# A trunk of two hybrid decoder layers: four gated merges in another place of VectorE's order

## What was changed

merge(4) and merge(5) stood in the last solve step, around VectorE's masking of Y and the remainder of lru 1; merge(6) stood in chunk 0 and merge(7) in chunk 1. Now merge(4) and merge(5) stand in chunk 0 and merge(6) and merge(7) in chunk 1, each pair behind the copies of U and the remainder of the gate's weights. No other engine's order is changed.

```diff
@@ -2298,14 +2298,10 @@
                 fill = [("gate", 5), ("gate", 6), ("gate", 7), ("lru", 0), ("lru", 1)]
                 for i in range(5):
                     m = const(f"off{2 << i}").unsqueeze(1).to_broadcast([P, NQ // 2, C])
-                    if i == 4:
-                        merge(4)
                     for par in range(2):
                         dve.wait_ge(*at(s_Y, 2 * i + par + 1))
                         st.mark(tt(Y_[:, par], bank(4 + par, 8, C), m, ALU.mult), s_Ye)
                     lo_to(*fill[i], further=False)
-                    if i == 4:
-                        merge(5)
                     if i < 2:
                         lru(2 * i)
                         lru(2 * i + 1)
@@ -2330,7 +2326,8 @@
                         st.mark(v.tensor_copy(Usb[r], bank(4 + par, 2, NW, C)[r, 0]), s_Ue)
                     lo_to("gate", 8 + c, further=False)
                     if c < 2:
-                        merge(6 + c)
+                        merge(4 + 2 * c)
+                        merge(5 + 2 * c)
                     if c < NC - 1:
                         dve.wait_ge(*at(s_Sn, c + 1))
                         pcb = pC[:, :, c:c + 1].to_broadcast([P, NW, C])
```

## What the kernel has to compute

```python
gates = jax.nn.sigmoid(z_gate.reshape(bsz, seq, N_BRANCH, D_MODEL))
merged = gates[:, :, 0] * y_s5 + gates[:, :, 1] * y_lru + gates[:, :, 2] * y_rw
x = layer_norm(ALPHA * x + merged @ mix_w_out[l], ln2_g[l], ln2_b[l])
```

## Where the time went without the edit

| | |
|---|---|
| time, median of 3 (lowest to highest) | 1626.41 us (1626.16 to 1626.56) |
| profiled execution: its own time, its span | 1626.41 us, 1624.5 us |
| TensorE matmul busy | 1582.0 us (97%) |
| VectorE busy | 1246.0 us (77%) |
| ScalarE busy | 777.1 us (48%) |
| granted TensorE clock | 0.994 |
| VectorE's idle time before the first copy of U, first layer and second | 1.7 us, 1.7 us |
| VectorE's idle time before the state update of chunk 1, first layer | 4.18 us |

### Profiler output for the unedited kernel

The page is one execution under the profiler, slowest core; times in us unless marked ns, Lnnn a source line. Parts: engine busy times, 40 slices in busy tenths (PEclk is TensorE's granted clock), DMA queues, the critical chain, the costliest instruction groups (busy, mean ns, idle before and its releaser), DMA issues.

```text
span 1624.5 us, 30976 instructions
## 1 busy us (share of the span) xinstructions
PE 1582.0 (97%) x13114; PEld 1416.0 (87%) x13114; DVE 1246.0 (77%) x1611; ACT 777.1 (48%) x989; POOL 243.7 (15%) x176
## 2 busy tenths in 40 slices
PE   8999999999999999999999999999999999999997
PEld 7888889988989988888888888899899999878886
DVE  6799899768658857766688998998686678587666
ACT  4554453653354555444455555346433545454443
POOL 2024520000000302101110435100000004010101
PEclk9999999999999999999999999999999999999999
DMA  8765644433536535656676556554334465456663
GB/s 233 219 186 181 207 137 137 132 116 109 150 110 210 177 130 156 193 184 194 205 193 188 188 182 182 156 142 125 103 115 145 130 207 169 143 156 188 189 192 132
DMA packets 380914, 267.72 MB, mean 165 GB/s; under 512 B 21132, under 2 KB 361576, under 8 KB 380776
## 3 DMA queue, kind: packets, MB, share of 16 engines
q1 hardware_dynamic: 377548, 255.16, 52.1%
q10 hardware_dynamic: 3228, 10.58, 1.9%
HBM read 264.66 MB, written 1.05 MB: 164 GB/s over the span
## 4 chain that ended last, share of the span: by engine, by line
PE 81%; DVE 13%; issue 3%; ACT 2%; ACTq 1%; POOL 0%; DVEq 0%
PE bank L759 18%; PE bank L762 9%; PE bank L732 8%; PE bank L733 7%; PE bank L734 7%; PE banks4to L734 6%; PE banks4to L732 6%; PE banks4to L733 6%; PE bank L745 3%; DVE ring_lo L1765 2%; DVE small L1784 1%; PE bank L792 1%; DVE x_tok L1779 1%; PE bank L801 1%; PE bank L1323 1%
## 5 line engine op out<-in xcount | busy, mean ns | idle before, releaser
L1765 DVE TENSOR_TENSOR ring_lo<-ring_raw,ring_hi 128x1024 fp32r<-128x1024 f32 x454 | 589.3, 1303 | 202.5 <-ACT ring_hi L1368 198.1
L1368 ACT ACTIVATE ring_hi<-ring_raw 128x1024 fp32r<-128x1024 f32 x460 | 485.4, 1058 | 469.2 <-PE bank L762 205.3
L759 PE MATMUL bank<-xT,ring_hi 128*128 128x512 f32 x1344 | 335.6, 392 | 0.0
L759 PEld LDWEIGHTS bank<-xT,ring_hi 128*128 128x128 f32 x1344 | 244.2, 189 | 45.5
L732 PE MATMUL bank<-xT,ring_hi 128*128 128x256 f32 x864 | 251.5, 291 | 3.1 <-DVE ring_lo L1765 2.7
L733 PE MATMUL bank<-xT,ring_hi 128*128 128x256 f32 x864 | 244.5, 283 | 0.0
L734 PE MATMUL bank<-xT,ring_lo 128*128 128x256 f32 x864 | 244.4, 283 | 0.0
L762 PEld LDWEIGHTS bank<-xT,ring_lo 128*128 128x128 f32 x1344 | 183.4, 190 | 13.1
L762 PE MATMUL bank<-xT,ring_lo 128*128 128x256 f32 x1344 | 187.4, 282 | 0.0
L732 PEld LDWEIGHTS bank<-xT,ring_hi 128*128 128x128 f32 x864 | 165.4, 191 | 9.4 <-issue 4.4
L733 PEld LDWEIGHTS bank<-xT,ring_hi 128*128 128x128 f32 x864 | 165.6, 192 | 0.6 <-issue 0.5
(11 more groups left out here) (337 smaller groups left out, 2454.4 us busy)
## 6 DMA issues: line engine op xcount, KB each, us to landing
ring_raw<-in_w_in_dram SPq DMA_DIRECT2D x100, 512.0 KB, 3.9
ring_raw<-in_ffn_wg_dram SPq DMA_DIRECT2D x88, 512.0 KB, 3.8
ring_raw<-in_ffn_wu_dram SPq DMA_DIRECT2D x88, 512.0 KB, 3.8
ring_raw<-in_ffn_wd_dram SPq DMA_DIRECT2D x88, 512.0 KB, 3.5
ring_raw<-in_xa_wkv_dram SPq DMA_DIRECT2D x32, 512.0 KB, 3.8
ring_raw<-in_s_glu_w_dram SPq DMA_DIRECT2D x16, 512.0 KB, 3.3
ring_raw<-in_mix_w_out_dram SPq DMA_DIRECT2D x16, 512.0 KB, 4.2
ring_raw<-in_xa_wq_dram SPq DMA_DIRECT2D x16, 512.0 KB, 4.2
```

The lines of the kernel that those rows point to most:

```text
L759: mm(both, hi[:, k, :], xT_both[:, :, k, :], start=(k == 0), stop=(k == ND - 1), skip_group_check=True)
L1368: return nc.scalar.activation(o, i, func, **kw)
L1765: st.mark(tt(lo_flat(n), raw_flat(n), hi_flat(i), ALU.subtract), s_lo["dve"])
```

## Forecast, written ahead of the run

The prediction took TensorE, busy for 97% of the span, as the bound. With 0 us gained and a 3.77 us standstill in each of two layers, 1626.4 + 7.5 = 1633.9 us, range 1631.8 to 1635.6.

## On the chip

Slower: a run takes 0.76% more time than it did.

The changed kernel takes 1638.68 us in the median of 4 runs (1637.49 to 1639.29), against 1626.29 us for the kernel before, also in 4 runs; the ratio is 1.0076 with a 95% interval of 1.0058 to 1.0093. It is slower by 12.4 us. The profiled execution took 1638.32 us, with a span of 1636.5 us where the kernel before had 1624.5 us.

What follows compares the result with a forecast made beforehand.

Steps and rivals of the forecast that it cites:

- The old places of merges 4 and 5 held nothing up, so moving them gains nothing.: Last solve step: taking merge(4) and merge(5) off VectorE frees nothing that TensorE waited for; 0 us gained.
- Gate 8 waits for merge(4), which takes the old slot of merge(6), and TensorE stands still for 3.77 us a layer.: Chunk 0: merge(4) ends at 435.25, so gate 8 starts at 435.39 us, not 431.62; TensorE stands still 3.77 us.
- Nothing behind gives the wait back, and the second merge of chunk 1 fits into idle time.: Behind gate 8 all shifts with TensorE; chunk 1's second merge takes about 1.4 us of VectorE, which idles 4.18 us there.
- The sum is twice the wait, 7.5 us; a slower clock behind 3.8 us of standstill is only a small uncertainty.: Two layers: 2 x 3.77 = 7.5 us; slower clock or first matmuls behind the standstill were a small uncertainty, given no size.

## Afterwards

### Why the change cost 12 us, and why 7.5 us were predicted

The main cause: gate 8's first product in chunk 0 takes the PSUM bank that merge(4) frees, and the change put merge(4) behind two copies and a weight remainder on VectorE, which start only when TensorE has already come to that claim. TensorE stands still for 3.7 us in each of the two layers, and the standstill drops its granted clock from 1.00 to 0.50, for all 24 matmuls of the half product that follows in the first layer and for 16 in the second. The wait is worth 7.4 us and the clock 3.9 us in the profiled execution; its span is 12.0 us longer, and for the rest, under 1 us, no cause was found. The time rose from 1626.29 to 1638.68 us. With merge(4) alone put back the kernel took 1625.96 us, against 1626.15 us for the kernel before on that chip.

- *The old places of merges 4 and 5 held nothing up, so moving them gains nothing.* Right. VectorE idles 2.25 and 1.74 us in the solve step after the change, and TensorE's start of U moved by 0.01 us (431.01 to 431.00).
- *Gate 8 waits for merge(4), which takes the old slot of merge(6), and TensorE stands still for 3.77 us a layer.* Right: the wait is 3.7 us, and merge(4) ends at 435.24 us where 435.25 were forecast. TensorE follows 0.05 us behind it, at 435.29 us; the sum had taken 0.14 us for this step, which makes 0.2 us in both layers together.
- *Nothing behind gives the wait back, and the second merge of chunk 1 fits into idle time.* Right. With merge(4) put back but merges 6 and 7 together in chunk 1 the time did not move, and with the wait filled by 28 matmuls of no use the kernel still took 7.6 us longer, so no later wait absorbed it.
- *The sum is twice the wait, 7.5 us; a slower clock behind 3.8 us of standstill is only a small uncertainty.* This step failed. The prediction left the clock out of the sum, as a remark beside the range, and the term measured 2.3 us in the first layer and 1.6 us in the second. With 28 matmuls laid into the wait the granted clock stayed at 1.00 and the kernel took 1633.73 us, which is what the prediction gave for the change. So the forecast of 1633.9 us is the price of gate 8's late start alone, without the lower clock that an idle TensorE got behind it.

That such a term exists could have been read from the trace of the kernel before. Around a layer norm of its second layer TensorE idles for 3 of 8 us, in waits of at most 1.8 us each. The stretch behind it has a lower clock, and in the next it is back. Columns are the stretch, its length, busy time and instructions of PE, PEld, DVE, ACT and POOL, the granted TensorE clock, the DMA share and GB/s:

```profile
1420.00:1428.00 8.00, 5.04 (x28) 3.84 (x26) 6.71 (x15) 3.08 (x4) 2.31 (x4) 0.95 0.54 147
1428.00:1436.00 8.00, 7.13 (x49) 6.73 (x48) 7.42 (x11) 5.11 (x10) 2.99 (x2) 0.84 0.00 0
1436.00:1444.00 8.00, 8.00 (x47) 7.00 (x47) 7.30 (x9) 5.95 (x7) 0.00 (x0) 1.00 0.78 232
```

These rows show the fall and not its size here, as the waits around them differ. That no wait inside the stretch of the change was longer than 0.4 us meant that the clock there had never been tried; the places where TensorE did idle for microseconds were elsewhere in the same trace. The Trainium skill, page "TensorE: Matmul & The Clock Gate", section "HAM oscillation — how this bites in real kernels", tells of waits of TensorE behind which the next tile starts at the lower clock. The trace agrees, with 0.21 us a matmul in the changed kernel's first layer ((440.14 - 436.08) us over 19 matmuls) in place of 0.12 us. By that section's rule the change would have come out above 1633.9 us.

### What to carry to other kernels

Before an operation that frees a buffer is moved, look up who claims the buffer next, and compare the claim's time with the new end of the operation: here the place of one merge, merge(4), carried the whole loss. When such a move makes a busy TensorE stand still for microseconds, add to the wait a term for the lower clock behind it, sized from rows of the same trace in which TensorE had stood still (the granted clock by stretch), and not from its busy share, which reads full at either clock. Leaving the operation where it was avoids both costs (1626.0 us here). If the wait can't be removed, matmuls with no use laid into it kept the clock: 1633.7 us in place of 1638.7 us here.

### What the runs showed of the hardware

- All four standstills of 3.7 us (two layers of the changed kernel, two of the kernel before with the wait alone) brought a lower clock, which cost 1.6 to 2.4 us each. Of two standstills of 2.4 us, in one execution of the changed kernel with merge(4) ahead of the weight remainder, at the same place of the program in its two layers, one was followed by it and one was not. I had not expected so short a standstill to bring it, nor that it would differ between the two layers.
- The clock did not fall at a fixed point of the wait. In the first layer of the changed kernel it fell while TensorE still stood (columns: the stretch, its length, busy time and instructions of PE, PEld, DVE, ACT and POOL, the granted TensorE clock, the DMA share and GB/s):

```profile
432.00:433.00 1.00, 0.00 (x0) 0.00 (x0) 0.94 (x3) 0.09 (x1) 0.00 (x0) 1.00 0.42 99
433.00:434.00 1.00, 0.00 (x0) 0.00 (x0) 0.97 (x2) 0.00 (x0) 0.00 (x0) 0.75 1.10 332
434.00:435.30 1.30, 0.01 (x1) 0.01 (x1) 1.23 (x3) 0.00 (x0) 0.00 (x0) 0.50 0.24 72
```

Behind the standstill of 2.4 us that was followed by the lower clock, matmuls still ran at 0.12 us each at first, and slowed down 1.1 us after TensorE had started again at 434.17 us (start, length, instruction):

```profile
435.15 0.12 PE bank L732
435.27 0.18 PE bank L733
435.45 0.22 PE bank L734
```
